# Retention's group norm: the mean moved from the outputs to the values, the variance product moved behind the gate products

### Which function is being tuned?

```python
def retention_chunk(state, qkv):
    ...
    scores = jnp.einsum('bnhd,bmhd->bhnm', qf, kf) * decay[None]
    inner = jnp.einsum('bhnm,bmhe->bnhe', scores, vf)
    ...
    cross = jnp.einsum('bnhd,bhde->bnhe', qf, state) * q_decay[None, :, :, None]
    new_state = (jnp.exp(log_g * c)[None, :, None, None] * state
                 + jnp.einsum('bmhd,mh,bmhe->bhde', kf, k_decay, vf))
    return new_state, inner + cross

def retention_mixer(h, w_in, gn_g, gn_b, w_out, pos, state0):
    q, k, v, g = jnp.split(h @ w_in, ...)
    ...
    o, state = retention_scan(q, k, v, state0)
    mu = jnp.mean(o, axis=-1, keepdims=True)
    var = jnp.mean(jnp.square(o - mu), axis=-1, keepdims=True)
    o = ((o - mu) * lax.rsqrt(var + EPS)).reshape(b, t, RET_V) * gn_g + gn_b
    y = (jax.nn.silu(g) * o) @ w_out
    return y, state
```

### What does the change do?

A value row is centred instead of an output: `copy_v` on ScalarE also sums each token's 256 values of a head into an extra column of `VR`, and VectorE then subtracts a 256th of the sum from the values (an operation on 128x2x256 elements). Since a prompt output is a weighted sum of such rows, it comes out of `values` with a mean of zero. The new state needs the values as they were: `prompt_state` takes the column of sums as a 257th column, and `new_state` adds a 256th of its result back. The outputs of the samples, of all heads, are centred once ahead of the loop (`sample_means` on TensorE, `centre_samples` on VectorE). In the loop `mean` and `centre` are gone, `outputs` squares straight from PSUM and from the sample outputs before it copies, and `variance(h)` stands behind the gate projections of head `h`. `normed` also waits for the copy.

```diff
+VS = EV + 2
...
-        VR = region("odd", "VR", 2, RV)
+        VR = region("odd", "VR", 2, H, VS)
...
                 for m in range(2):
-                    last = mm(PB[2 + h % 2][:, EV:2 * EV], KD[:, h % 2, m * P:(m + 1) * P],
-                              VR[:, m, h * EV:(h + 1) * EV], start=(m == 0), stop=(m == 1))
+                    last = mm(PB[2 + h % 2][:, EV - 1:2 * EV], KD[:, h % 2, m * P:(m + 1) * P],
+                              VR[:, m, h, 0:EV + 1], start=(m == 0), stop=(m == 1))
                 last.then_inc(s_rp, 1)
 
-            def mean(h):
-
-                pe.wait_ge(s_oe, h + 1)
+            def sample_means():
+
+                o = OS[:, :, :].rearrange("p h (j b) -> p h j b", j=2)
+                for j in range(2):
+                    last = mm(PB[5][:, 0:H * NS].rearrange("p (h b) -> p h b", b=NS), const_("mean_ev"), o[:, :, j, :],
+                              start=(j == 0), stop=(j == 1))
+                last.then_inc(s_om, 1)
+
+            def variance(h):
+
+                pe.wait_ge(s_oq, h + 1)
                 if h >= 1:
                     pe.wait_ge(s_ort, h)
-                for j in range(2):
-                    last = mm(PB[5][:, 0:T], const_("mean_ev"), OD[:, h % 2, j, :], start=(j == 0), stop=(j == 1))
-                last.then_inc(s_om, 1)
...
+            sample_means()
             scores(0)
             for h in range(H):
                 if h + 1 < H:
                     scores(h + 1)
-                if h >= 1:
-                    variance(h - 1)
                 values(h)
                 prompt_state(h)
                 for n in gates_in(h):
                     gate_group(n)
-                mean(h)
+                if h + 1 < H:
+                    variance(h)
...
                 for t in range(2):
-                    last = func(VR[:, t, c * IC:(c + 1) * IC], PB[2][:, t * IC:(t + 1) * IC], ACT.Copy,
-                                scale=RNT[:, t:t + 1])
+                    last = func(VR[:, t, c, 0:EV], PB[2][:, t * IC:(t + 1) * IC], ACT.Copy,
+                                scale=RNT[:, t:t + 1], accum_out=VR[:, t, c, EV:EV + 1])
...
             def outputs(h):
 
+                o = OS[:, h, :].rearrange("p (j b) -> p j b", b=NS)
+                if h == 0:
+                    act.wait_ge(s_od, 1)
+                if h >= 2:
+                    act.wait_ge(s_ov, h - 1)
+                func(OQ[:, h % 2, :, SEQ:T], o, ACT.Square)
                 act.wait_ge(s_o, h + 1)
+                func(OQ[:, h % 2, :, 0:SEQ], PB[4][:, :].rearrange("p (j n) -> p j n", n=SEQ), ACT.Square)\
+                    .then_inc(s_oq, 1)
                 if h >= 2:
                     act.wait_ge(s_yl, 2 * (h - 1))
-                func(OD[:, h % 2, :, SEQ:T], OS[:, h, :].rearrange("p (j b) -> p j b", b=NS), ACT.Copy)
+                func(OD[:, h % 2, :, SEQ:T], o, ACT.Copy)
                 func(OD[:, h % 2, :, 0:SEQ], PB[4][:, :].rearrange("p (j n) -> p j n", n=SEQ), ACT.Copy)\
                     .then_inc(s_oe, 1)
-
-            def squares(h):
-
-                act.wait_ge(s_od, h + 1)
-                if h >= 2:
-                    act.wait_ge(s_ov, h - 1)
-                func(OQ[:, h % 2], OD[:, h % 2], ACT.Square).then_inc(s_oq, 1)
...
                         .then_inc(s_v3l, 1)
+                    V.scalar_tensor_tensor(out=VR[:, :, c - 1, 0:EV],
+                                           in0=VR[:, :, c - 1, EV:EV + 1].to_broadcast([P, 2, EV]), scalar=-1.0 / EV,
+                                           in1=VR[:, :, c - 1, 0:EV], op0=ALU.mult, op1=ALU.add)
...
-                V.tensor_copy(RP[:, h % 2, :], PB[2 + h % 2][:, EV:2 * EV]).then_inc(s_rpe, 1)
-
-            def centre(h):
-
-                dve.wait_ge(s_om, h + 1)
-                V.tensor_tensor(OD[:, h % 2], OD[:, h % 2],
-                                PB[5][:, 0:T].rearrange("p (o n) -> p o n", o=1).to_broadcast([P, 2, T]),
-                                ALU.subtract).then_inc(s_od, 1)
+                mean = VR[:, 0, h, EV + 1:EV + 2]
+                link(V.tensor_scalar(mean, PB[2 + h % 2][:, 2 * EV - 1:2 * EV], 1.0 / EV, None, ALU.mult))
+                V.tensor_scalar(RP[:, h % 2, :], PB[2 + h % 2][:, EV - 1:2 * EV - 1], mean, None, ALU.add)\
+                    .then_inc(s_rpe, 1)
+
+            def centre_samples():
+
+                dve.wait_ge(s_om, 1)
+                o = OS[:, :, :].rearrange("p h (j b) -> p h j b", j=2)
+                V.tensor_tensor(o, o, PB[5][:, 0:H * NS].rearrange("p (h o b) -> p h o b", o=1, b=NS)
+                                .to_broadcast([P, H, 2, NS]), ALU.subtract).then_inc(s_od, 1)
...
                 link(V.reciprocal(RS[:, h % 2, :], RS[:, h % 2, :]))
+                dve.wait_ge(s_oe, h + 1)
...
             dve.wait_ge(s_decay, 16)
+            centre_samples()
             decayed_scores(0)
             for h in range(H):
-                if h >= 1:
-                    centre(h - 1)
```

More of the change, by code:

```diff
@@ L67 @@
 CGT = -(-W // CG_N)
-ARENA = 22816
+ARENA = 22848
 MAXI = 13
@@ L223, in build @@
         SB = NS * EV
-        at_y = 2 * H * T + 2 * RV
+        at_y = 2 * H * T + 2 * H * VS
         at_r = at_y + 2 * 2 * H * T + H * 2 * P
@@ L1137, in values @@
                     out = PB[4][:, j * SEQ:(j + 1) * SEQ]
-                    v = VR[:, :, h * EV + j * P:h * EV + (j + 1) * P]
+                    v = VR[:, :, h, j * P:(j + 1) * P]
                     mm(out, v[:, 0, :], SC[:, h % 2, 0:SEQ], start=True, stop=False)
@@ L1146, in prompt_state @@
                 for m in range(2):
-                    last = mm(PB[2 + h % 2][:, EV:2 * EV], KD[:, h % 2, m * P:(m + 1) * P],
-                              VR[:, m, h * EV:(h + 1) * EV], start=(m == 0), stop=(m == 1))
+                    last = mm(PB[2 + h % 2][:, EV - 1:2 * EV], KD[:, h % 2, m * P:(m + 1) * P],
+                              VR[:, m, h, 0:EV + 1], start=(m == 0), stop=(m == 1))
                 last.then_inc(s_rp, 1)
-            def mean(h):
-                pe.wait_ge(s_oe, h + 1)
-                if h >= 1:
-                    pe.wait_ge(s_ort, h)
+            def sample_means():
+                o = OS[:, :, :].rearrange("p h (j b) -> p h j b", j=2)
                 for j in range(2):
-                    last = mm(PB[5][:, 0:T], const_("mean_ev"), OD[:, h % 2, j, :], start=(j == 0), stop=(j == 1))
+                    last = mm(PB[5][:, 0:H * NS].rearrange("p (h b) -> p h b", b=NS), const_("mean_ev"), o[:, :, j, :],
+                              start=(j == 0), stop=(j == 1))
                 last.then_inc(s_om, 1)
@@ L1162, in variance @@
                 pe.wait_ge(s_oq, h + 1)
+                if h >= 1:
+                    pe.wait_ge(s_ort, h)
+                else:
+                    pe.wait_ge(s_od, 1)
                 for j in range(2):
@@ L1638, in _ @@
             for h in range(H):
-                if h >= 1:
-                    squares(h - 1)
                 if h + 1 < H:
@@ L1653, in _ @@
                     gate(n)
-            squares(H - 1)
             root(H - 1)
@@ L2066, in _ @@
                     scaled_gate(n)
-            centre(H - 1)
             prepare(C_OUTO + 2)
```

### What did one profiled run look like?

How to read it: one execution, slowest core, us unless ns; L and a number is a source line. 1 busy time by engine, 2 the same in 40 slices (tenths; PEclk the granted TensorE clock), 3 DMA queues, 4 the chain that set the end, 5 groups by cost and what they waited for, 6 DMA issues and landing times.

```text
span 1620.0 us, 40822 instructions
## 1 busy us (share of the span) xinstructions
PE 1564.9 (97%) x18491; PEld 1347.8 (83%) x18491; DVE 540.8 (33%) x821; ACT 381.9 (24%) x545; POOL 72.8 (4%) x95
## 2 busy tenths in 40 slices
PE   7999999999999899779999999999999999999998
PEld 6967899999998788678798698798788787886985
DVE  5877566655976576410010100100000000101022
ACT  5434544444355474200010000100100000100000
POOL 3024000000001000000000000000000000000100
PEclk9979999999999999989999999999999999999999
DMA  9533378756569424879999999999999999999992
GB/s 300 190 101 117 109 259 280 238 195 213 166 227 307 146 92 162 347 264 383 386 407 383 400 384 403 402 386 403 399 386 403 402 385 400 406 381 398 401 377 110
DMA packets 187164, 490.05 MB, mean 302 GB/s; under 512 B 8798, under 2 KB 66403, under 8 KB 186738
## 3 DMA queue, kind: packets, MB, share of 16 engines
q1 hardware_dynamic: 177498, 453.29, 75.2%
q0 software_dynamic: 9504, 34.24, 6.2%
HBM read 462.65 MB, written 25.33 MB: 301 GB/s over the span
## 4 chain that ended last, share of the span: by engine, by line
PE 90%; ACT 4%; DVE 3%; issue 1%; DMA 1%; POOL 1%; POOLq 0%; SPq 0%; DVEq 0%; ACTq 0%
PE bank L1269 27%; PE bank L1309 12%; PE bank L1271 10%; PE bank L711 9%; PE bank L712 9%; PE bank L713 9%; PE bank L1302 6%; PE bank L858 2%; PE bank L1281 1%; ACT WH L1363 1%; PE bank L900 1%; PE bank L780 1%; DVE WL L1719 1%; PE bank L1058 0%; PE bank L1164 0%
## 5 line engine op out<-in xcount | busy, mean ns | idle before, releaser
L1269 PE MATMUL bank<-MW,moe_XE 128*32 128x384 f32 x3840 | 432.8, 489 | 0.0
L1271 PE MATMUL bank<-MW,moe_XE 128*32 128x128 f32 x3840 | 427.6, 273 | 0.0
L1271 PEld LDWEIGHTS bank<-MW,moe_XE 128*32 128x32 f32 x3840 | 417.3, 110 | 1.4
L711 PE MATMUL bank<-HH,WH 128*128 128x264 f32 x960 | 278.6, 290 | 2.7 <-DVE HL L1883 1.4
L712 PE MATMUL bank<-HL,WH 128*128 128x264 f32 x960 | 274.2, 286 | 0.0
L713 PE MATMUL bank<-HH,WL 128*128 128x264 f32 x960 | 274.0, 285 | 0.0
L1269 PEld LDWEIGHTS bank<-MW,moe_XE 128*32 128x32 f32 x3840 | 260.7, 108 | 8.2 <-issue 5.1
L1719 DVE TENSOR_TENSOR WL<-ring,WH 128x2048 fp32r<-128x2048 f32 (+1 forms) x79 | 181.4, 2298 | 119.8 <-ACT WH L1363 119.8
L711 PEld LDWEIGHTS bank<-HH,WH 128*128 128x128 f32 x960 | 182.9, 191 | 7.6 <-issue 6.6
L1692 ACT ACTIVATE moe_SI<-bank 128x384 f32<-128x384 f32 x56 | 24.9, 488 | 683.4 <-PE bank L1269 683.4
L712 PEld LDWEIGHTS bank<-HL,WH 128*128 128x128 f32 x960 | 183.1, 191 | 0.3
(11 more groups left out here) (355 smaller groups left out, 1670.1 us busy)
## 6 DMA issues: line engine op xcount, KB each, us to landing
MW<-in_moe_w_up SPq DMA_DIRECT2D x80, 1024.0 KB, 10.7
MW<-in_moe_w_gate SPq DMA_DIRECT2D x80, 1024.0 KB, 9.2
moe_MORE<-in_moe_w_down SPq DMA_DIRECT2D x56, 1024.0 KB, 10.6
MW<-in_moe_w_down SPq DMA_DIRECT2D x56, 1024.0 KB, 10.1
moe_MORE<-in_moe_w_gate SPq DMA_DIRECT2D x32, 1024.0 KB, 10.0
moe_MORE<-in_moe_w_up SPq DMA_DIRECT2D x32, 1024.0 KB, 9.4
ring<-in_w_in_odd SPq DMA_DIRECT2D x24, 1024.0 KB, 5.4
ring<-in_ffn_w_gate SPq DMA_DIRECT2D x11, 1024.0 KB, 7.3
```

The costliest lines, as they stand in the source:

```text
L711: mm(out, lh, rh, start=start, stop=False)
L1269: a = mm(out[strip(s), 0:FM], x, w[:, kk, i * FW:i * FW + FM], start=(k == 0), stop=(k == DK - 1))
L1271: b = mm(out[strip(3), s * P:(s + 1) * P], x, w[:, kk, i * FW + FM:(i + 1) * FW], start=(k == 0 and s == 0), stop=(k == DK - 1 and s == ST ...
```

### What were the times without the change?

| | before |
|---|---|
| time, median of 3 runs | 1619.35 us (1619.17 to 1622.26) |
| the profiled execution's time / span | 1621.74 us / 1620.0 us |
| TensorE busy | 1564.9 us (97%) |
| VectorE busy | 540.8 us (33%) |
| ScalarE busy | 381.9 us (24%) |
| 445 to 524 us of the span (values): TensorE, VectorE, ScalarE busy | 76.62, 56.55, 42.87 of 79 us |
| 551 to 610 us (loop over heads): TensorE, VectorE, ScalarE busy | 53.40, 43.22, 42.30 of 59 us |

### What was predicted before the run?

The prediction took the loop to be bound by ScalarE and VectorE handing work to each other, not TensorE. Savings of 4.6 us less 2.2 us of additions gave 2.4 us faster, 1617 us, 8 times in 10 within 1610.5 to 1621.5.

### What happened to the run time?

Run time stayed within half a per cent, up by 0.21%.

The change takes 1624.13 us (median of 13 runs, 1620.35 to 1626.2) against 1619.65 us of the kernel before (13 runs beside it, 1616.03 to 1622.26). The ratio is 1.0021, with a 95% interval of 1.0014 to 1.0028: slower by 3.4 us by the ratio (4.5 us between the medians), where 2.4 us faster was forecast, and outside the forecast range.

The account below looks back on a forecast made before the run.

Parts of the forecast that it names:

- The loop over heads is bound by ScalarE and VectorE handing work to each other: Retention loop: ScalarE-VectorE cycle falls from 11.75 to 11.25 us, 0.5 us a head over five steady heads, 2.5 us saved.
- the first head: First head of the retention loop, taken as bound by TensorE: 0.7 us saved.
- The additions to the value stage: Value stage: centring and two summing copies, exposed in the last two heads, 1.9 us; sample means ahead of loop, 0.3 us.
- the 0.95 us: Value stage, per head: 0.62 us centring plus 0.15 us for each of two summing copies; a projection hides it for most heads.
- The tail of the loop: End of the retention loop: the last variance no longer waits, 1.4 us saved.
- 4.6 us saved: Retention loop in all: 2.5 us from five steady heads, 0.7 us from the first head, 1.4 us from the tail.
- The strongest way to the slower side: Value stage shows 0.95 us in all eight heads (7.6 us), the loop's cycle gives only 3 us: 1624 us.
- The chance given to a slowdown by over 0.2%: Whole kernel: slower by over 0.2%, chance 0.12, against 0.46 within 0.2% and 0.42 faster by over 0.2%.

### Why was the prediction wrong?

The main cause: the work that the change adds to the stage of the values costs more than its loop over heads gives. With the value stage of the change alone the kernel took 1625.52 us, 0.30% or 4.9 us more than before; with its loop alone 1617.36 us, 0.21% or 3.4 us less. Together they measured 0.21% more, 3.4 us. And the loss lies in the place of the added operation: with the centring of the values moved behind the state updates, and all else as in the change, the kernel took 1617.79 us, 0.18% less than before. In the traces the place itself is 2.3 us; the rest goes with TensorE's clock, which fell to 1.2 GHz behind the waits that the change made longer.

Point by point:

- The loop over heads is bound by ScalarE and VectorE handing work to each other, not by TensorE, so removing some 2 us of TensorE a head (by the rows 1.05 us of product and 0.86 us of wait) brings only some 0.5 us: right. The period went from 11.75 to 11.16 us, where 11.25 was forecast, the first head gave the 0.7 us that it was put at, and the whole loop went from 82.37 to 78.38 us.
- The additions to the value stage, forecast at 1.9 us there and 0.3 us for the means of the samples: this is the first step that failed. It measured 3.4 us in the first trace and 6.2 us in a second one. The two ends of the stage came out at 0.85 us between the last two heads and 1.0 us behind them (0.5 us for the last head and 0.5 us for the samples' means), 1.9 us together where 2.2 us was put. The step said that a projection hides the 0.95 us for most heads. It doesn't: the period of a middle head went from 9.02 to 9.30 us, 1.4 us over five heads, and that of the first head grew by 0.2 us. The added delay was 0.8 us, 0.61 us for the centring and 0.19 us for both summing copies, which were put at 0.15 us each (0.62 + 0.30 is moreover 0.92 us and not 0.95). Of these 0.8 us a middle head hides 0.5 us: in the kernel before, TensorE took the fourth outer product of a head 0.8 us after the first state update had ended, and in the change 0.2 us after it.
- The tail of the loop and the start of the output projection, forecast as part of 4.6 us saved, 1.4 us of it in the tail: the second step that failed. TensorE, now ahead of the others, reached the scores of the last head and the output projection before VectorE had copied the new state out of PSUM, and waited 2.5 and 3.9 us. The loop thus ended with VectorE's copy and gave 4.0 us. After both waits the granted clock was at 1.2 GHz, for 3.4 and 6.8 us (the second spell began in the wait), where the kernel before had kept 2.4 GHz. The first spell cost nothing: a second trace without it has the same loop, 78.39 us. The output projection took 51.97 us instead of 50.28, so 1.7 us of the 4.0 us went there, and 2.3 us were left of the 4.6 us. With the copy of the state moved ahead of the reciprocal the two stages took 7.1 us less together, and the kernel 1616.44 us, 0.26% under before.
- The clock had no term in the forecast at all. The value stage of the change, traced four times with the same order of work (in the change twice, with the state's copy moved, and under the old loop, there without the samples' means), took 86.12, 87.74, 88.43 and 90.47 us, with no, 3.4, 6.8 and 10.2 us at the lower clock, in spells behind TensorE's waits of 1.8 to 2.9 us. The change makes two of those waits longer (2.13 to 2.9 us, and 1.4 to 1.8 us). The Trainium skill, "TensorE: Matmul & The Clock Gate", section "What's actually happening", says of the first matmuls of a kernel that the number of those that run at the lower clock varies from run to run. The two traces of the change show the like in its middle, 87.74 and 90.47 us. The kernel before was traced here once only over this stage, at 84.31 us with one spell of 3.4 us. Over the whole span its mean granted clock was 0.983 to 0.986 in 45 runs, and that of the change 0.979 to 0.982 in 24 runs, so the change spends more time at 1.2 GHz.
- The strongest way to the slower side was named as the value stage's 0.95 us showing in all heads, 1624 us. The time came out at 1624.13 us, but that is luck, as the division is another: 0.28 us and not 0.95 us in the middle heads, the clock beside it, and a loop that gave 4.0 us and not 3. The chance given to a slowdown by over 0.2%, 0.12, was too small.

What stays open is why a wait of the same length is followed by the lower clock in one run and not in another, and why the value stage and the loop, changed one at a time, add up to 1.5 us where the whole measured 2.9 to 3.4; the intervals of the ratios allow it.

### What carries over to other kernels?

Work moved from a loop where it is waited for to an earlier stage is free only where it stands behind everything that another engine awaits there: a 0.69 us operation in each of eight heads cost 2.3 us in all in front of the state updates, with more through the clock, and moving it behind them took the kernel from 0.21% over the old one to 0.18% under it. Idle time of the engine (2.4 us a head here) is no proof of room; look at the instruction that stands behind the new one and at how soon its result is needed. And when a change lets one engine run ahead, go through what it waits for next: here a copy out of PSUM that had never mattered held it up twice, and with that copy moved the kernel took 7.6 us less by the ratios.

### What did the runs show of the hardware?

- ScalarE's `accum_out` adds an instruction of its own, a read of the accumulator of 0.19 to 0.20 us, to a copy of 0.47 us on 128x256 elements. The reads overlap the copies in part: two summing copies delayed what stood behind them by 0.19 us (1.88 us instead of 1.69 us from the first copy to VectorE's row behind them).
- Waits of TensorE between 1.8 and 3.9 us were followed by the lower clock in some traces and not in others: the same wait of 2.9 us in the value stage was followed by a window at 0.83 or 0.85 in the two traces of the change and by none (1.00) with the state copied out first, and the same wait of 2.5 us before the scores of the last head by a window at 0.83 in one trace of the change and by 1.00 in the other.
- Time at 1.2 GHz cost less than half of its length in the value stage: 10.2 us of it went with 4.4 us (86.12 to 90.47 us). Where TensorE then waited for another engine, it cost nothing: the loop over heads took 78.38 us with a spell of 3.4 us and 78.39 us without.
